# The order of VectorE's work at the start of the feed-forward weight columns

## The edit

In VectorE's list of both feed-forward blocks, the sums of weight column 2, which stood in three pieces between the combines of the first two columns, become one call behind combine(1, 21). combine(1, 22) moves behind combine(0, 21) and gate(1, 0). The numbers by which others wait for the combines of columns 0 and 1 follow the new order: 22 and 21 of column 0 are the third and fourth, those of column 1 the fifth and sixth.

```diff
             def combined(self, c, what):
                 if c < 2:
-                    return self.comb({11: 1, 22: 3, 21: 5}[what] + c)
+                    return self.comb({11: 1, 22: 3, 21: 4}[what] + (c if what == 11 else 2 * c))
                 return self.comb(3 * c + (21, 22, 11).index(what) + 1)
...
                 if self.second:
                     multiply(0, 0)
-                weight_sums(2, (5, 6))
                 combine(0, 22)
                 if self.second:
                     multiply(0, 1)
-                weight_sums(2, (7,))
-                combine(1, 22)
-                weight_sums(2, (4,))
                 combine(0, 21)
                 gate(1, 0)
+                combine(1, 22)
                 gate(1, 1)
                 combine(1, 21)
+                weight_sums(2)
                 up(1, 0)
                 weight_sums(3)
                 up(1, 1)
```

## What the kernel has to compute

```python
def causal_depthwise_conv(a, w, b):
    y = lax.conv_general_dilated(
        a, w[:, None, :].astype(a.dtype), window_strides=(1,), padding=[(CONV_W - 1, 0)],
        dimension_numbers=('NWC', 'WIO', 'NWC'), feature_group_count=C)
    return y + b.astype(a.dtype)
...
        v = rmsnorm(h, norm_ffn_w[l])
        gate = causal_depthwise_conv(v @ w_gate[l], conv_w[l], conv_b[l])
        h = h + (jax.nn.silu(gate) * (v @ w_up[l])) @ w_down[l]
...
def conv_ffn(h, w_up, conv_w, conv_b, w_down):
    z = h @ w_up
    zc = conv_w[2] * z + conv_w[1] * shift_right(z, 1) + conv_w[0] * shift_right(z, 2) + conv_b
    g, u = zc[..., :D_FF], zc[..., D_FF:]
    return (jax.nn.gelu(g, approximate=True) * u) @ w_down
```

## Where the time went without the edit

| | |
|---|---|
| median of 3 runs | 2756.73 us (2756.6 to 2757.77) |
| the profiled execution | 2757.77 us, span 2756.0 us |
| granted TensorE clock, mean | 0.994 |
| TensorE busy | 2692.4 us (98%) |
| VectorE busy | 1392.6 us (51%) |
| ScalarE busy | 896.8 us (33%) |
| GpSimd busy | 1461.3 us (53%) |

### Profiler output for the unedited kernel

The page is one execution under the profiler, slowest core; times in us unless marked ns, Lnnn a source line. Parts: engine busy times, 40 slices in busy tenths (PEclk is TensorE's granted clock), DMA queues, the critical chain, the costliest instruction groups (busy, mean ns, idle before and its releaser), DMA issues.

```text
span 2756.0 us, 34347 instructions
## 1 busy us (share of the span) xinstructions
PE 2692.4 (98%) x13446; PEld 2204.8 (80%) x13446; DVE 1392.6 (51%) x1911; ACT 896.8 (33%) x1418; POOL 1461.3 (53%) x1410
## 2 busy tenths in 40 slices
PE   7999997999999999999999999999999999999998
PEld 6989895888888888888797777788777888887887
DVE  5365638276545531724404334446669766764122
ACT  5253418233112221313113333324455222222032
POOL 3641410568778777775432221247224878775873
PEclk9999999999999999999999999999999999999999
DMA  6433331522222255345443322443011222226442
GB/s 217 165 111 100 107 100 39 176 81 80 92 92 77 79 184 203 123 130 101 120 102 87 108 95 96 153 138 125 25 58 61 94 90 77 92 87 221 151 153 99
DMA packets 184600, 309.41 MB, mean 112 GB/s; under 512 B 7045, under 2 KB 118000, under 8 KB 184440
## 3 DMA queue, kind: packets, MB, share of 16 engines
q1 hardware_dynamic: 137728, 214.45, 24.5%
q10 hardware_dynamic: 46711, 92.77, 9.5%
HBM read 232.18 MB, written 75.01 MB: 111 GB/s over the span
## 4 chain that ended last, share of the span: by engine, by line
PE 85%; DVE 8%; ACT 2%; issue 2%; POOL 1%; DMA 1%; ACTq 0%; DVEq 0%; POOLq 0%
PE PS L1040 26%; PE PS L291 22%; PE PS L1054 17%; PE PS L1723 4%; PE PS L2793 3%; PE PS L1729 3%; PE PS L1780 2%; PE PS L2427 2%; PE PS L2469 1%; PE PS L2497 1%; PE PS L2485 1%; DVE SC L658 1%; DVE SC L2241 1%; PE PS L588 0%; DVE SC L2267 0%
## 5 line engine op out<-in xcount | busy, mean ns | idle before, releaser
L3491 POOL CAST WH<-raw 128x512 fp32r<-128x512 f32 (+1 forms) x240 | 183.1, 777 | 926.4 <-issue 740.0
L291 PE MATMUL PS<-UH,WH 128*128 128x512 f32 x1040 | 425.2, 409 | 8.3 <-DVE UL L739 3.6
L291 PE MATMUL PS<-UH,WL 128*128 128x512 f32 x1040 | 406.4, 391 | 0.0
L291 PE MATMUL PS<-UL,WH 128*128 128x512 f32 x1040 | 405.9, 390 | 0.0
L3495 POOL TENSOR_TENSOR WL<-raw,WH 128x512 fp32r<-128x512 f32 (+1 forms) x240 | 338.3, 1421 | 0.0
L1592 POOL TENSOR_TENSOR WL<-raw,WH 128x512 fp32r<-128x512 f32 x176 | 256.5, 1468 | 0.0
L291 PEld LDWEIGHTS PS<-UH,WH 128*128 128x128 f32 x1040 | 195.5, 188 | 70.0 <-issue 19.5
L1040 PE MATMUL PS<-UL,WH 128*128 128x512 f32 x640 | 249.2, 389 | 2.0 <-ACT SC L1149 1.2
L1040 PE MATMUL PS<-UH,WH 128*128 128x512 f32 x640 | 249.2, 389 | 1.1 <-DVE SC L1305 0.9
L1040 PE MATMUL PS<-UH,WL 128*128 128x512 f32 x640 | 249.0, 389 | 0.0
L291 PEld LDWEIGHTS PS<-UL,WH 128*128 128x128 f32 x1040 | 195.8, 188 | 42.1 <-issue 4.6
(11 more groups left out here) (396 smaller groups left out, 5880.9 us busy)
## 6 DMA issues: line engine op xcount, KB each, us to landing
raw<-in_w_down SPq DMA_DIRECT2D x44, 1024.0 KB, 5.7
raw<-in_w_up SPq DMA_DIRECT2D x33, 1024.0 KB, 5.2
raw<-in_w_in SPq DMA_DIRECT2D x27, 1024.0 KB, 11.5
act_rows<-SC SPq DMA_DIRECT2D x22, 1024.0 KB, 4.0
ULf<-act_rows SPq DMA_DIRECT2D x28, 512.0 KB, 3.6
raw<-in_w_gate SPq DMA_DIRECT2D x11, 1024.0 KB, 5.4
raw<-in_w_out SPq DMA_DIRECT2D x8, 1024.0 KB, 5.8
xres<-XTf ACTq DMA_DIRECT2D x16, 512.0 KB, 2.8
```

Of the source, the lines that this page charges most:

```text
L291: mm = pe.matmul(PS[:, banks[f], :], w[:, k, f * P:(f + 1) * P], u[:, k, half(h)], start=(k == 0 and j == 0), stop=(k == n_k - 1 and j == 2))
L3491: pool.tensor_copy(wh[slot][:, cols], raw[slot % 2][:, cols]).then_inc(hi_done[slot], 1)
```

## Forecast, written ahead of the run

TensorE, running products back to back, was taken to bound both feed-forward blocks. Late starts of 4.1 and 4.4 us make 8.5 us a block, 17.0 in all: 2756.7 + 17.0 = 2773.7 us, between 2769.5 and 2777.0.

## Measured

The kernel now needs 0.88% more time.

The change made the kernel slower by more than forecast: 2781.78 us median of 4 runs (2778.2 to 2783.14) against 2756.81 us (2756.6 to 2757.77), a ratio of 1.0088 with a 95% interval of 1.007 to 1.0105. That is 25.0 us where 17.0 were forecast; the range ended at 2777.0 us. The profiled execution took 2783.64 us, with a span of 2781.9 us. Busy times hardly moved: TensorE 2692.4 to 2700.3 us, VectorE 1392.6 to 1399.5, GpSimd 1461.3 to 1460.6.

What follows compares the result with a forecast made beforehand.

Steps and rivals of the forecast that it cites:

- The direction: Whole kernel: the change makes it slower, chance 0.96; within 0.2% 0.03, faster 0.01.
- the two late starts: Both feed-forward blocks: products (1,4) and (2,1) start late on TensorE, 8.5 us a block in all.
- combine(1,22) makes product (1,4) late: First block: product (1,4) may start near 654.05 us instead of 649.89, 4.1 us lost; second block taken alike.
- the late sums make product (2,1) late: First block: product (2,1) starts near 663.9 us instead of 655.33; 4.4 of the 8.5 us come from this step.
- that a late start costs only its idle time: TensorE in both blocks: late arrivals are paid in full, with products at 2.72 us each; 17.0 us in all.
- that later columns have the slack to let the delay neither grow nor shrink: Columns after column 2: slack on VectorE and GpSimd keeps the delay at 8.5 us a block.

## Review

### Why the prediction was wrong

The direction and the two late starts were right; what follows a late start was not in the sum. The change cost 25.0 us by the medians (2756.81 to 2781.78), against 17.0 forecast.

**Right: combine(1,22) makes product (1,4) late.** The forecast had it wait for combine(0,21), the two gate steps and the combine itself, 4.1 us a block. The trace shows TensorE start it 4.2 us late, with an idle time of 4.06 us put down to VectorE's combine. With this move alone the kernel took 2768.59 us against 2753.94.

**Right: the late sums make product (2,1) late.** The forecast chain of first sum, GpSimd's rounding and its subtraction was 3.64 us; it measured 3.61, and the wait 4.5 us against 4.4 forecast. With the late sums alone the kernel took 2771.20 us against 2753.94.

**Wrong: that a late start costs only its idle time.** The sum took each product as 2.72 us before and behind a wait. Behind both waits the granted clock of TensorE was 0.50 to 0.51 for 3 to 5 us, its level of 1.2 GHz; it had been 1.00 until the engine stood idle for 4.06 and 4.38 us. The matmuls started 0.43 us apart instead of 0.23. Product (1,4) took 1.7 us longer and product (2,1) 2.6, with 0.1 behind them: 4.4 us a block, 8.8 us in all. With 17 and 18 more matmuls in the idle time, on operands that nobody writes (they spoil a part of the result), the clock stayed at 1.00 and the next matmuls started 0.23 us apart, though the product's own operands were just as fresh and VectorE and GpSimd just as busy. Of the 4.4 us a block 0.2 were left. So the idle time is the cause. The Trainium skill, page "TensorE: Matmul & The Clock Gate", section "Wait — 56ns, not 53.3ns?", gives 426.7 ns from start to start for 512 columns at 1.2 GHz and 215.7 ns at 2.4 GHz; the trace agrees on the first (0.43 us) and shows 0.227 us for the second, 5% more.

**Wrong: that later columns have the slack to let the delay neither grow nor shrink.** The prediction looked for slack on VectorE and GpSimd only. The load of weight strip 4 waits for the sums and low halves of column 2, so in the first block it was issued 61.1 us behind the phase's start instead of 41.5, and SyncE issues in order. With the sums and the up step later, the store of the second group's products was issued 0.5 and 1.0 us behind this 1 MB load on the same queue, where the kernel before had issued it 5.4 and 11 us behind that load. It landed after 8.3 and 9.1 us instead of 4.0 and 4.6. ScalarE's gate tap waits for that landing, the snapshots stand behind the tap in ScalarE's list, and product (3,6) waits for a snapshot: 0.5 us in the first block, 2.75 us and another half-clock stretch of 2.5 us in the second. Beyond what the kernel before waited there, that was 0.7 and 4.3 us. With the store issued first it landed in 4.0 and 5.1 us and this wait was gone. The Trainium skill, page "DMA: Bandwidth & Descriptors", section "Queues, rings and completion order", says that each DMA engine consumes a queue's descriptors in ring order; the store's longer landing behind the load agrees.

**Main cause of the 25 us:** TensorE stands idle twice a block, in front of a product whose combine VectorE now makes late and in front of one whose weight sums it now makes late, and loses clock behind each wait. Of the 30.9 us by which the two product phases grew, 17.5 are the two late starts in each block (4.2 and 4.55 us), 8.8 the slower products behind them, all but 0.4 by the lower clock, and 5.1 the wait behind the store with its own clock loss, less 0.5 for waits of the kernel before that went. The traces' spans differ by 25.9 us because the changed kernel's first phase happened to begin 6.6 us earlier (610.6 instead of 617.3 us), and 1.6 us came on behind the second. That start is not the change's: the same code ahead of the first phase took 617.3 and 613.7 us in two executions of the unchanged kernel. What the 1.6 us are is open; this last part took 257.6 or 259.2 us in each of the traces. So the 25.0 us make the miss look smaller than it was: by the phases, 30.9 us against 17.0, it was 14 us and not 8.

The losses overlap and don't add. With the filling matmuls alone the time was 2781.77 us against 2753.94, 27.8 us more, and the phases grew by 28.1 us instead of 30.9, since TensorE then reached the wait behind the store earlier and waited 3.3 and 4.2 us there. With the store first alone it was 2777.91 us against 2753.94, and the phases grew by 22.2 us; 2.2 us of that gain are a shorter stretch at the lower clock, not the store's. With both the phases grew by 17.6 us, and the time was 2772.26 us against 2755.05, 17.2 us more, which is what the prediction's 17.0 us of plain idle time stands for. What part of the wait behind the store would remain had only the sums of column 3 come earlier was not tried.

### What to carry to other kernels

Where TensorE runs back to back, price a new wait of three or four microseconds at more than its length: here 4.1 to 4.3 us of idle in front of a product cost 1.6 to 1.7 us more behind it and 4.4 to 4.6 us cost 1.5 to 2.6 more, while one wait of 3.3 us cost nothing more and one of 2.75 us cost 2.5, and the trace shows at once by the granted clock or the spacing of the matmuls whether it did. When an engine's list is reordered, follow each later result to the queue that carries it away as well: a store that slips behind a big load delays whoever waits for its buffer, and through an in-order list also work that never needed it. And judge a fix by the length of the stage, with the next wait in view: keeping the clock up behind both waits left the first block's stage as long as it was, because the next wait grew.

### What the runs showed of the hardware that was not expected

An idle time of three microseconds cost clock in one place and not in another. A wait of 3.26 us in the kernel with only the sums late was followed by matmuls 0.23 us apart, one of 3.27 us in the kernel with the two waits filled by matmuls 0.43 us apart, and so was one of 2.75 us in the changed kernel, behind which a product of 12 took 5.3 us instead of 2.72. All thirteen waits of 4.0 us or more in the product phases of these traces were followed by matmuls 0.43 us apart. Behind three of them the first three or four matmuls still ran at the spacing of the full clock and the slow ones began after them; in the 4.38 us wait of the changed kernel, on the other hand, the mean granted clock from 654.8 to 659.1 us was 0.84, so it fell before the wait had ended. Here the clock did not fall at the wait's end but at a time of its own. Nor was the slow stretch always as long: behind a wait of 4.38 us the same product took 5.3 us in the changed kernel and 4.2 us in the one with the store first.
